# Routing of 14 of 16 token tiles moved into the end of the output stage, and the first weight splits moved to earlier waits

## The edit

In the first stage ACT no longer makes the first high part ahead of the loop but after the second tile's normalisation; the second follows one tile later, and the third's one tile later than before. The low parts move from tiles 5, 6 and 7 to tiles 2, 3 and 6, the first two ahead of the shift. In the output stage ACT applies the sigmoid directly to the logits in PSUM, for 14 tiles in step 17 and for two after the last step; DVE computes ranks, best group and normalised token weights for these 14 and then for the two, all before the block ends. `dispatch` begins with the best group and the shares. The buffer `x2` is gone: residual and norm work in place in `h2`, whose four buffers must then be free before the residual is written.

```diff
                 normalise(0)
-                high_w(0, 1)
                 for t in range(TILES):
                     if t + 1 < TILES:
                         normalise(t + 1)
-                    if t == 0:
-                        high_w(1, 1)
-                    if t == 1:
+                    if t < 2:
+                        high_w(t, 1)
+                    if t == 2:
                         act.wait_ge(third_loaded, 16)
                         nc.scalar.copy(ps.pair[:, 0], ps.raw[:]).then_inc(w_high, 1)
...
                         statistics(t + 1)
+                    if t in (2, 3):
+                        low_w(t - 2, t - 2)
                     if t > 0:
                         shift(t - 1)
                     if t + 1 < TILES:
                         mean_shift(t + 1)
-                    if t in (5, 6):
-                        low_w(t - 5, t - 5)
-                    if t == 7:
+                    if t == 6:
                         dve.wait_ge(w_high, 3)
...
             def _(act):
+                def scores(t0, t1, done):
+                    act.wait_ge(logit_done, done)
+                    for b in range(2):
+                        nc.scalar.activation(by_token(score[:])[:, t0 + b:t1:2],
+                                             lg[:, b, t0 // 2 * E:t1 // 2 * E].rearrange("p (t e) -> p t e", e=E),
+                                             ACT.Sigmoid).then_inc(scored, 1)
...
+                    if isinstance(s, int) and s == TILES + 1:
+                        scores(0, LATE, TILES - 2)
...
                 steps(act, step)
-                act.wait_ge(logit_done, TILES)
-                for b in range(2):
-                    nc.scalar.copy(logits[:, b::2], lg[:, b, 0:TILES // 2 * E].rearrange("p (t e) -> p t e", e=E)
-                                   ).then_inc(logits_copied, 1)
+                scores(LATE, TILES, TILES)
...
                     dve.wait_ge(h_loaded[b], 16 * ((s - 1) // 2 + 1))
+                    hq = (q - 1) % HR
+                    if not first(s, HR + 1):
+                        dve.wait_ge(h2_stored[hq], 16 * ((s - 1) // HR))
+                        dve.wait_ge(turned, s - HR)
...
-                        nc.vector.scalar_tensor_tensor(out=x2[:, b, x], in0=h[:, b, x], scalar=ALPHA,
+                        nc.vector.scalar_tensor_tensor(out=h2[:, hq, x], in0=h[:, b, x], scalar=ALPHA,
...
+                def route(t0, t1):
+
+                    n, ts, gs = t1 - t0, slice(t0, t1), slice(t0 * EG, t1 * EG)
+                    link(nc.vector.tensor_tensor(by_token(sel[:])[:, ts], by_token(score[:])[:, ts],
+                                                 bias[:].unsqueeze(1).to_broadcast([P, n, E]), ALU.add))
+                    ranks(rank[:, gs], sel[:, gs], ahead[:, gs])
+                    link(nc.vector.tensor_scalar(taken[:, gs], rank[:, gs], 2.0, None, ALU.is_lt))
+                    link(nc.vector.tensor_tensor(rank[:, gs], sel[:, gs], taken[:, gs], ALU.mult))
+                    link(nc.vector.tensor_reduce(g_score[:, gs], rank[:, gs], AX_X, ALU.add))
+                    ranks(by_group(g_rank[:, gs]), by_group(g_score[:, gs]), ahead[:, ts])
+                    link(nc.vector.tensor_scalar(best[:, gs], g_rank[:, gs], 1.0, None, ALU.is_lt))
+                    link(nc.vector.tensor_tensor(taken[:, gs], taken[:, gs], score[:, gs], ALU.mult))
+                    link(nc.vector.tensor_tensor(taken[:, gs], taken[:, gs],
+                                                 best[:, gs].unsqueeze(2).to_broadcast([P, n * EG, EG]), ALU.mult))
+                    link(nc.vector.tensor_reduce(denom[:, ts], by_token(taken[:])[:, ts], AX_X, ALU.add))
+                    link(nc.vector.reciprocal(denom[:, ts], denom[:, ts]))
+                    link(nc.vector.tensor_reduce(share[:, ts],
+                                                 taken[:, gs].rearrange("p (t g) e -> p t e g", g=EG), AX_X, ALU.add))
+                    link(nc.vector.tensor_tensor(share[:, ts], share[:, ts],
+                                                 denom[:, ts].unsqueeze(2).to_broadcast([P, n, EG]), ALU.mult))
+
                 steps(dve, step)
+                dve.wait_ge(bias_loaded, 16)
+                dve.wait_ge(consts, 3)
+                dve.wait_ge(scored, 2)
+                route(0, LATE)
+                dve.wait_ge(scored, 4)
+                route(LATE, TILES)
...
 def dispatch(...)
-                nc.gpsimd.memset(ahead[:], 0.0).then_inc(consts, 1)
...
                 pool.wait_ge(shares_done, 1)
+                pool.wait_ge(id_entries_done, 1)
...
-                nc.scalar.activation(score[:]..., logits[:], ACT.Sigmoid).then_inc(scored, 1)
...
-                (sel, ranks, taken, g_score, ranks, best, as in route, for all 16 tiles)
+                nc.vector.tensor_copy(best[:], picked).then_inc(counted, 1)
                 dve.wait_ge(counted, 1)
+                link(nc.vector.tensor_copy(share_hi[:], share))
+                nc.vector.tensor_tensor(share_lo[:], share, f32(share_hi[:]), ALU.subtract).then_inc(shares_done, 1)
...
-                (denom, its reciprocal, weight, share, share_hi and share_lo after rows_done)
```

More of the change, by code:

```diff
@@ L1376, in _, with mix_out @@
                     last.then_inc(product_done, 1)
-def mix_out(nc, sem, merged, w_o, w_lo_first, w_loaded, h_dram, ln_g, ln_b, w_router, h2_dram, logits, ident, dn_w,
-            dn_split):
+def mix_out(nc, sem, merged, w_o, w_lo_first, w_loaded, h_dram, ln_g, ln_b, w_router, h2_dram, best, share, bias,
+            bias_loaded, ident, dn_w, dn_split):
     HR = 4
@@ L1397, in mix_out @@
         b_row = sb("mo_b", [P, D])
-        x2 = sb("mo_x2", [P, 2, D])
+        TG = TILES * EG
+        score = sb("mo_score", [P, TG, EG])
+        sel = sb("mo_sel", [P, TG, EG])
+        rank = sb("mo_rank", [P, TG, EG])
+        taken = sb("mo_taken", [P, TG, EG])
+        ahead = sb("mo_ahead", [P, TG, EG, EG])
+        g_score = sb("mo_g_score", [P, TG])
+        g_rank = sb("mo_g_rank", [P, TG])
+        denom = sb("mo_denom", [P, TILES])
         h2 = sb("mo_h2", [P, HR, D])
@@ L1429, in mix_out @@
         logit_done = sem("mo_logit_done")
-        logits_copied = sem("mo_logits_copied")
+        scored = sem("mo_scored")
+        chain = sem("mo_chain")
         dn_loaded = [sem(f"mo_dn_loaded{b}") for b in range(2)]
@@ L1439, in mix_out @@
         flat = lambda a: a.rearrange("p o d -> p (o d)")
+        by_token = lambda a: a.rearrange("p (t g) e -> p t (g e)", g=EG)
+        by_group = lambda a: a.rearrange("p (t g) -> p t g", g=EG)
+        LATE = TILES - 2
         def steps(eng, step):
@@ L1483, in step @@
                     if isinstance(s, int) and s == 3:
-                        sp.wait_ge(consts, 2)
+                        sp.wait_ge(consts, 3)
                         for c in range(4):
@@ L1503, in _ @@
                 nc.gpsimd.memset(zeros[:], 0.0).then_inc(consts, 1)
-                pool.wait_ge(consts, 2)
+                nc.gpsimd.memset(ahead[:], 0.0).then_inc(consts, 1)
+                pool.wait_ge(consts, 3)
                 def step(s, q, product):
@@ L1585, in step @@
                         dve.wait_ge(residual, 2 * s - 1 + c)
-                        nc.vector.bn_stats(stats[:, b, 6 * c:6 * c + 6], x2[:, b, c * NT:(c + 1) * NT]
+                        nc.vector.bn_stats(stats[:, b, 6 * c:6 * c + 6], h2[:, hq, c * NT:(c + 1) * NT]
                                            ).then_inc(stat_chain, 1)
@@ L1596, in step @@
                         x = slice(c * NT, (c + 1) * NT)
-                        nc.vector.scalar_tensor_tensor(out=x2[:, b, x], in0=x2[:, b, x], scalar=mv[:, b, 0:1],
+                        nc.vector.scalar_tensor_tensor(out=h2[:, hq, x], in0=h2[:, hq, x], scalar=mv[:, b, 0:1],
                                                        in1=g_row[:, x], op0=ALU.subtract, op1=ALU.mult
                                                        ).then_inc(centred, 1)
[L1600 to L1603, removed]
                     dve.wait_ge(rstd_done, s)
@@ L1607, in step @@
                         dve.wait_ge(centred, 2 * s - 1 + c)
-                        nc.vector.scalar_tensor_tensor(out=h2[:, hq, x], in0=x2[:, b, x], scalar=mv[:, b, 3:4],
+                        nc.vector.scalar_tensor_tensor(out=h2[:, hq, x], in0=h2[:, hq, x], scalar=mv[:, b, 3:4],
                                                        in1=b_row[:, x], op0=ALU.mult, op1=ALU.add
                                                        ).then_inc(h2_done, 1)
-                steps(dve, step)
+                count = [0]
@@ new lines, in link, with ranks @@
+                def link(op):
+                    count[0] += 1
+                    op.then_inc(chain, 1)
+                    dve.wait_ge(chain, count[0])
+                def ranks(out, x, ahead):
+                    for i in range(EG):
```

(36 more changed lines are left out.)

## The program it belongs to

```python
h = layer_norm(x, ln_in_g, ln_in_b)
proj = h @ w_in                                   # 1024 x 5120, start of the mixer
...                                               # three token mixers, gated merge -> merged
h = layer_norm(ALPHA * h + merged @ w_o, ln_mix_g, ln_mix_b)
scores = sigmoid(h @ w_router)                    # 16 experts in 4 groups of 4
sel = (scores + router_bias).reshape(n_tok, 4, 4)
group_score = top_k(sel, 2)[0].sum(-1)
best_group = argmax(group_score, -1)
# the two best experts of the best group; their scores divided by their sum are the weights
top_w = top_s / sum(top_s)
h = layer_norm(ALPHA * h + experts(h, top_idx, top_w), ln_ffn_g, ln_ffn_b)
```

## Where the time went without the edit

| what | value |
|---|---|
| median of 3 runs | 1972.75 us (1972.18 to 1973.18) |
| the profiled execution's own time | 1971.33 us |
| its span | 1969.8 us |
| PE busy | 1838.2 us, 93% |
| PEld busy | 1522.2 us, 77% |
| DVE busy | 888.5 us, 45% |
| ACT busy | 531.7 us, 27% |
| POOL busy | 430.4 us, 22% |

### Profiler output for the unedited kernel

One profiled execution on the slowest core, in us unless ns is written; L12 is line 12 of the kernel. 1 busy time (PEld: TensorE's weight loads), 2 busy tenths in 40 slices (PEclk: granted clock), 3 DMA queues, 4 the chain that ended last, 5 costly groups with the idle time before them and its releaser, 6 DMA issues. The chain is left out here.

```text
span 1969.8 us, 25348 instructions
## 1 busy us (share of the span) xinstructions
PE 1838.2 (93%) x8798; PEld 1522.2 (77%) x8799; DVE 888.5 (45%) x1371; ACT 531.7 (27%) x785; POOL 430.4 (22%) x444
## 2 busy tenths in 40 slices
PE   3999999989999989999999996999999959999996
PEld 2788888877787768878888885787888857888885
DVE  6700000022332316666666654887554444444454
ACT  4422222232332314444444432002222201111110
POOL 5613233223333311020111100000332320111111
PEclk9999999999999999999999998999999979999999
DMA  6626656666665652332424117895655475627410
GB/s 234 224 103 207 228 198 209 212 206 204 248 236 201 230 168 76 112 111 91 130 72 129 38 36 241 227 255 180 214 191 204 155 310 227 266 108 300 149 51 33
DMA packets 120118, 345.33 MB, mean 175 GB/s; under 512 B 12257, under 2 KB 24673, under 8 KB 106721
## 3 DMA queue, kind: packets, MB, share of 16 engines
q1 hardware_dynamic: 102896, 262.40, 39.5%
q0 software_dynamic: 17136, 81.80, 11.9%
HBM read 206.79 MB, written 146.28 MB: 179 GB/s over the span
## 5 line engine op out<-in xcount | busy, mean ns | idle before, releaser
L61 DVE TENSOR_TENSOR w_lo<-w_raw,w_hi 128x1024 fp32r<-128x1024 f32 x39 | 61.8, 1585 | 424.7 <-ACT w_hi L55 395.2
L1188 DVE TENSOR_TENSOR_SCAN at_s<-at_s 128x512 f32<-128x512 f32 (+3 forms) x160 | 175.2, 1096 | 64.7 <-POOL at_s L1002 37.1
L69 PE MATMUL np_acc<-hT_hi,w_hi 128*128 128x512 f32 x480 | 188.8, 393 | 0.7 <-ACT np_out L315 0.7
L70 PE MATMUL np_acc<-hT_lo,w_hi 128*128 128x512 f32 x480 | 187.6, 391 | 0.0
L71 PE MATMUL np_acc<-hT_hi,w_lo 128*128 128x512 f32 x480 | 187.4, 390 | 0.0
L69 PE MATMUL gm_acc<-hT_hi,w_hi 128*128 128x512 f32 x384 | 154.2, 402 | 4.4 <-ACTq L697 4.4
L69 PE MATMUL at_acc<-hT_hi,w_hi 128*128 128x512 f32 x384 | 152.3, 397 | 6.0 <-PEq L574 6.0
L71 PE MATMUL at_acc<-hT_hi,w_lo 128*128 128x512 f32 x384 | 151.4, 394 | 0.0
L70 PE MATMUL at_acc<-hT_lo,w_hi 128*128 128x512 f32 x384 | 151.4, 394 | 0.0
L70 PE MATMUL gm_acc<-hT_lo,w_hi 128*128 128x512 f32 x384 | 151.4, 394 | 0.0
L71 PE MATMUL gm_acc<-hT_hi,w_lo 128*128 128x512 f32 x384 | 150.9, 393 | 0.0
(11 more groups left out here) (254 smaller groups left out, 3732.4 us busy)
## 6 DMA issues: line engine op xcount, KB each, us to landing
ex_split_scratch<-ps_pair POOLq DMA_DIRECT2D x32, 1024.0 KB, 5.3
gu_w<-ex_split_scratch SPq DMA_DIRECT2D x32, 1024.0 KB, 10.1
mb_gate<-projT_scratch SPq DMA_DIRECT2D x32, 768.0 KB, 8.0
w_raw<-w_in_in SPq DMA_DIRECT2D x39, 512.0 KB, 5.5
projT_scratch<-np_out SPq DMA_DIRECT2D x64, 256.0 KB, 3.0
ps_raw<-gu_w_in POOLq DMA_DIRECT2D x32, 512.0 KB, 6.3
dn_split_scratch<-mo_dn_pair SPq DMA_DIRECT2D x16, 1024.0 KB, 4.9
dn_w<-dn_split_scratch SPq DMA_DIRECT2D x4, 4096.0 KB, 15.0
```

Of the source, the lines that this page charges most:

```text
L61: nc.vector.tensor_tensor(w_lo[:, b], w_raw[:, b], f32(w_hi[:, b]), ALU.subtract).then_inc(w_split, 1)
L69: nc.tensor.matmul(out, w_hi[:, b, w], hT_hi[:, k, x], start=k == 0, stop=False)
L70: nc.tensor.matmul(out, w_hi[:, b, w], hT_lo[:, k, x], start=False, stop=False)
L1188: nc.vector.tensor_tensor_scan(x, x, x, start, ALU.mult, ALU.min).then_inc(scanned, 1)
```

## Forecast, written ahead of the run

In both touched stretches PE was taken to wait for other engines, so savings there should reach the end. First stage 4.8 us plus dispatch 4.4 us net made 9.2 us off: 1963.5 us, range 1958.5 to 1968.5.

## Measured

The kernel now needs 0.53% less time.

The kernel after took 1962.1 us (median of 9 runs, 1958.91 to 1969.06), against 1972.75 us for the kernel before in the same comparison (9 runs, 1969.43 to 1975.85). The ratio is 0.9947, 95% interval 0.9935 to 0.9959, which is 8.1 to 12.8 us of 1972.75. The profiled execution spans 1960.3 us, 9.5 us less than the one before.

The account below looks back on a forecast made before the run.

Parts of the forecast that it names:

- 4.8 us off in the first stage: First stage: earlier sixth-tile transposes (2.3 us), closed PE idle (2 us) and recovered clock (0.5 us) save 4.8 us.
- 4.4 us off around the dispatch: Output stage's end and dispatch: a shorter dispatch, less a block ending 3.3 us later, saves 4.4 us net.
- the low parts in the early waits bring the sixth tile's transposes 2.3 us earlier: First stage: two low parts placed in early waits start the sixth tile's transposes, before at 43.88 us, about 2.3 us earlier.
- most of the idle before 60 us closes (2 us) and the clock gives back 0.5 us: First stage: of 2.7 us idle PE before 60 us, 2 us closes; the 0.85 clock behind it recovers 0.5 us.
- the output stage's block ends 3.3 us later: Output stage's end: added DVE work for 14 tiles and the two last ends the block near 1584 instead of 1581.
- the dispatch gives back 7.7 us: Dispatch: counting matmul starts about 1.2 us behind the start, not 8.4 (7.2 us off); ready shares save another 0.5 us.
- their slack to hold: Expert weight loads: starting 3 us later and needed 4 us sooner, they were still expected to arrive in time.
- The rival, ending at about 1975 us: Output block 9 us late, expert weights late, first stage's low parts no cheaper: about 1975 us; any slowdown given 0.02.

## Looking back

### Why the prediction was right, and where its terms were wrong

The forecast was 1963.5 us, range 1958.5 to 1968.5, faster; measured were 1962.1 us. It counted 4.8 us off in the first stage and 4.4 us off around the dispatch. The traces show 8.1 us and 2.1 us. The sum came out near because two errors ran against each other, which is luck in part.

**Main cause.** Most of the measured gain comes from the first stage, where the matmul engine begins its unbroken run earlier (at 47.15 instead of 59.66 us), because two of three subtractions that make low parts of weights no longer stand between the fifth and the eighth tile's transposes on VectorE. With the first stage's edits alone the kernel took 1966.92 us against 1974.4 us (ratio 0.9952, interval 0.9934 to 0.997), and the second stage's first product started at 409.3 us, as with the whole change (409.1), instead of 417.2. With the routing's edits alone it took 1970.68 us (ratio 0.9977, interval 0.9964 to 0.999), and the stretch that they touch, from the last output products to the experts' first transposes, became 2.1 us shorter (43.0 instead of 45.1 us). As intervals of time the two overlap (5.9 to 13.0 us and 2.0 to 7.1 us); that the first stage has the larger share rests on these marks in the traces.

**The step that the low parts in the early waits bring the sixth tile's transposes 2.3 us earlier: undersized.** They came 4.6 us earlier (39.27 instead of 43.88 us). With the low parts alone moved they came 2.2 us earlier, about what was forecast. The forecast named the wait of ScalarE that held up the second tile's normalisation, but its sum has no term for freeing it: with the high parts alone moved, the transposes came 1.8 us earlier. The remaining 0.6 us arise when both are moved: the early low parts then delay the fifth tile by 0.8 us instead of 1.4. The two take 2.8 us together then, and 4.5 with the low parts alone moved; how much of the 0.6 us this makes was not run by itself. A low part does not cost 3.24 us by nature. That was its time beside GpSimd's scaling, a subtraction of two tensors beside a product of two tensors; in the first early wait that product was ending (0.08 us of overlap) and only a 128x1 operation followed on GpSimd, and the same subtraction took 1.23 us. The second began 0.5 us before such a product ended and took 1.60 us. The Trainium skill, page "SBUF — State Buffer", section "Who interferes with whom", says that a VectorE instruction with two SBUF inputs contends with a GpSimd instruction that reads SBUF; the trace agrees, 3.25 us in the one case and 1.23 in the other.

**The step that most of the idle before 60 us closes (2 us) and the clock gives back 0.5 us: right in kind, somewhat low.** The pause of 2.7 us is gone, and the granted clock in 56 to 64 us is 1.00 instead of 0.79 (up to 1.7 us of 8). Before, it stood at the lower level (0.50, 1.2 GHz) from about 59 to 62.5 us, from the end of the pause on. Start, pause and clock add up to at most 4.6 + 2.7 + 1.7 = 9.0 us, of which 8.1 arrive at the second stage.

**Which half of the first stage's edit does it.** The low parts' place does: with it alone the kernel took 1968.3 us against 1974.4 (ratio 0.9966, interval 0.9953 to 0.9979), the pause was gone and the clock whole. With the high parts' place alone it took 1972.85 us (ratio 0.9992, interval 0.9981 to 1.0002), and pause and clock stayed. The two help each other: with the low parts moved alone, the first one met GpSimd's scaling at 18.24 us and took 3.25 us; with both edits it ran when that was over, in 1.23 us. The forecast named the 6.98 us for which ScalarE held up the second tile as the first cost; freed alone, it gives 1.8 us at the sixth tile, because GpSimd then waits for the first tile's store.

**The step that the output stage's block ends 3.3 us later: right within half a microsecond.** It was 3.7 us. By the forecast's own figures, 1570.5 + 7.2 + 2 + 4.3 = 1584.0, it should read 3.0 us and not 3.3. The six comparisons of the 14 tiles took 3.33 us beside GpSimd's 2.38 us subtraction, where for 16 tiles in the dispatch they had taken 1.39 us: 1.9 us more beside GpSimd, against "up to 2 us" in the forecast. The two late tiles took 4.1 us (1571.09 to 1575.21) against 4.3.

**The step that the dispatch gives back 7.7 us: oversized by 2 us.** It gave 5.7 us. The first part held: the counting matmul stands 1.15 us behind the stage's start instead of 8.38, 7.2 us off as forecast. The later part failed. The last VectorE operation of the stage ended 7.4 us sooner behind its start (20.2 instead of 27.6 us), 0.3 us short of the forecast, and the expert block was entered 2.15 us behind it instead of 0.5 us, which is 1.6 of the 2 us that are missing. The traces put this down to the weight loads: with four of the eight loads issued later, the entry came 0.53 us behind the last operation, and with all eight, in two traces, it came 22.3 and 22.4 us behind the stage's start, though the last operation ended at 19.8 in the one and 20.2 us in the other. The first gather's landing is not what it waits for, since with that gather issued later, 1.3 us of delay remained. These last two variants stand on one trace each. The forecast did look at these loads and expected their slack to hold; for the products it held (the first expert product starts 3.7 us behind the first transposes, 3.6 before), but the change of block itself was caught in their traffic. Before, that traffic was over by 1606 us, 3 us ahead of the entry at 1609.13.

**The rival, ending at about 1975 us, did not come.** It needed a block that ends 9 us late and low parts that cost at tiles 2 and 3 what they cost at 5 and 6. The block ended 3.7 us late. Of the low parts one alone had cost 3.6 us between the fifth and the sixth tile; in the early waits both together delayed the fifth tile by 0.8 us.

### What to carry to other kernels

Price a moved operation by the engine that will run beside it at its new place: the same VectorE subtraction took 3.25 us beside a GpSimd product of two tensors and 1.23 us without one. Where one edit frees an engine at the head of a chain and another moves work into that chain's waits, give each its own term, and a third for the two together: here they were 1.8, 2.2 and 0.6 us. A stage that is shortened under a bulk load may be held at its end by that load's traffic, as here by 1.6 us, even where no instruction in it waits for the load; look at what the transfers do at the new end. And where two edits are forecast as one sum, mark their stretches in the trace apart, because a sum that fits can hide two terms that don't.

### What was not expected of the hardware

The entry into a block came later while the DMA engines were full: 2.15 and 2.56 us behind the last operation with eight 1024 KB loads and a gather (about 418 GB/s up to the entry in the first of these traces), 1.32 us with the eight loads alone, 0.53 us with half the loads and the gather. No instruction at that place waits for them; which transfer it is was not settled.

Freeing the second tile's normalisation by 6.7 us (16.81 to 10.13 us) moved the next limit to a store: the first tile's `h`, issued at 14.40 us in the kernel after, held GpSimd's scaling of the third tile until 21.07 us, while the stretch from 8 to 16 us ran at a DMA share of 0.95 and 374 GB/s.

Untouched stages scatter from run to run, and not all alike. The stretch of some 1150 us from the first gate product to the last output products took between 1144.7 and 1151.4 us in eight traces in which its code is all but the same. The first stage's end stood at 417.2 and 418.6 us in two traces of one code, and at 407.8 to 409.8 us in four of the other. The stretch from the last output products to the experts' first transposes took 45.1 us in each of four traces and 43.0 us in both of two. So 2 us are a finding in the last of these stretches and none in the first.
